# One transformer layer on eight cores: neighbourhood bias loaded into four buffers, and divisions, transposes and halo steps moved in the order of work

## The chip, the cores and the metric

The kernel runs on all 8 cores of one Trainium2 chip as one program. The time is that of the slowest core in device microseconds (us). Each core takes two prompts of 256 tokens (512 rows) and a strip of 256 sample rows (4 grid rows of 64), and the cores exchange nothing.

## The reference, cut to what matters

```python
# prompts (rows "P"): conditioning from c_ctx; sample (rows "O", own 256 plus one halo row each side): from c
h  = modulate(rmsnorm(x, g_mix_pre), sh1, sc1)
qa, ka, va, qb, kb, vb = project(h, w_in)
oa = ctx_self_attn(qa, ka, va, None)                  # prompts, 8 heads, softmax over 256 keys
ob = ctx_self_attn(qb, kb, vb, sink_b)                # prompts, 8 heads on 2 kv heads, with a sink
# sample: oa = neighborhood_attn(... rpb_a ...)       # 8x16 window with a bias table, plus 256 cached keys
#         ob = window_attn(rope_2d(qb), rope_2d(kb))  # +-128 keys, plus 256 cached keys, with a sink
x  = x + gt1 * rmsnorm(concat(rmsnorm(oa, g_a), rmsnorm(ob, g_b)) @ w_out, g_mix_post)
h  = modulate(rmsnorm(x, g_ffn_pre), sh2, sc2)
u  = conv3(h @ w_up)                                  # 3 taps along the tokens, so one halo token each side
x  = x + gt2 * rmsnorm((silu(gate) * val) @ w_down, g_ffn_post)
```

## The kernel before, in words

**Order of the work.** `schedule()` (L157) writes one list of steps by hand. Each engine's program walks the same list and issues its own part of each step, so every engine meets its steps in list order, and semaphores join them. The steps that matter:

- `nq`, `nr`, `nx`: sum of squares, root, and scaling of one 128-row tile for a norm (VectorE or ScalarE, ScalarE, VectorE). `tp` and `t2` transpose the scaled tile on TensorE, and VectorE or ScalarE evicts it. `mod` applies scale and shift to eight chunks (VectorE).
- `qk u`: scores of unit u (TensorE) and their exponential into `PT` (ScalarE, L915). `pv u`: values and row sums (TensorE, L650 or L679).
- `fin n`: the division of pair n. ScalarE takes Ln and Exp of the sums (L931 or L933, then L936), VectorE multiplies into `OT` (L1150), GpSimd squares `OT` into `sq` (L1334).
- `gn g`: the group norm after four pairs: ones-matmul over `sq` (TensorE, L712), Ln and Exp into `rg` (ScalarE, L943, L946), four products into `OTnP` or `OTnO` (VectorE, L1170).
- `wo`, `woA`: output projection (L723). `yg`, `rs`, `res`: its norm, gate and residual. `m2P`: the second modulation for three prompt tiles (L1012).
- `cm`, `gt`, `gr`: conditioning matmuls on a 1 MB piece of `w_mod` (L580) and a small transpose of the gate.
- `hy`, `hs`, `hx`, `hh`: the two halo rows of the FFN: their output projection (L736), two sums over partitions (L743), residual and norm on tiny tiles (L1200 to L1231). `up u`: the first three channel blocks of the up projection, for the 512 prompt columns.

**Stages.** First norms and projections of the prompts. Then the prompts' attention: 16 units (one pair of heads each, 8 pairs for two prompts), in slots that `attn()` (L133) writes: slot k holds `qk k`, `pv k-2`, `fin k-2` and at times a `gn`. Between the slots' own steps stands the sample's work: norms of its six tiles in slots 1 to 9 (`more`), its projections from slot 7 on (`wp`). `pv k` writes the bank that `fin k-2` has read. Then the sample's attention: pairs 4 to 7 (window heads), each in four units, then pairs 0 to 3 (neighbourhood heads) in five units c0, c1, u1, u2, u3; beside them the prompts' output projection, with `t2` for tiles 0 to 2 and `m2P`. Then the tail: output projection of tiles 3 to 5, the halo, `up 0` to `up 2`. Last the FFN: 44 channel blocks up (L687), the taps on ScalarE, VectorE and GpSimd, and the down projection (L776).

**The neighbourhood bias.** Units u1 to u3 of pair i start with a matmul that adds the bias tile `HB` (L614): 128 x 2 x 1161 in bf16, loaded and cast from `nabias` by GpSimd's queue (`load_hb`, L1260). There are two buffers (L419). Pairs 0 and 1 are loaded at the end of the prompts' attention. Pair 2's load waits for `qk` of pair 0's u3, pair 3's for that of pair 1.

**GpSimd's queue.** Every load that casts goes through it, in the order of the list: two `w_mod` pieces early, `w_out`, then a `w_mod` piece after each `cm` or `gt` (pieces 8 to 11 in this stretch), the bias tiles, and `wu` (w_up) tiles, two each at `fin` 18, 20, 21, 22, 23. Four more go at `hy`, the rest in the FFN. `wu7` to `wu9` lie where `hT_W`, the sample's transposed input, lay before.

Of the kernel before, what the change touches and what calls it, by code (L numbers as in the profile page):

```python
# [6 lines left out]
BF16 = mybir.dt.bfloat16  # L7
# [13 lines left out]
HBW = 1161  # L21
# [74 lines left out]
NUP = 16  # L96
# [60 lines left out]
def schedule():  # L157
    s = norm(0) + [("nq", 1), ("nr", 1), ("nx", 1), ("tp", 0)] + norm(2) + [("tp", 1)] + norm(3) + [("tp", 2), ("wc", 2), ("tp", 3)]
    s += [("cm", 2), ("cm", 3), ("cm", 0), ("cm", 1), ("mod", 0, 0)]
    s += [("kv", t) for t in range(4)] + [("K", t) for t in range(4)]  # L160
    for c in range(4):
        s += [("qa", c), ("KT", c)]
    s += [("V", t) for t in range(4)]

    more = {k: [("qb", k)] for k in range(4)}
    for j in range(6):
        for d, x in ((1, ("nq", 4 + j)), (2, ("nr", 4 + j)), (3, ("nx", 4 + j)), (4, ("tp", 4 + j))):
            more.setdefault(j + d, []).insert(0, x)
    more[6].append(("mod", 1, 0))
    more[9].append(("mod", 1, 1))  # L170
    wp = [("kaW", c, 0) for c in range(4)] + [("gt", 4)] + [("kaW", c, 1) for c in range(4)] + [("gt", 5)]

    for x in (("qbO", 0), ("qbO", 1), ("kbW", 0), ("kbW", 1)):
        wp += [x, ("qaO", sum(y[0] == "qaO" for y in wp))]
    wp += [("gr", 0), ("qbO", 2), ("vbW",), ("qbO", 3), ("cm", 6), ("vx",)]
    wp += [("vaW", t) for t in range(3)] + [("cm", 7)] + [("vaW", t) for t in range(3, 6)]
    pa = attn(0, NUP)
    done = 0
    for k, st in enumerate(pa):
        s += st + more.get(k, [])  # L180
        if k >= 7:
            upto = (k - 6) * len(wp) // (len(pa) - 7)
            s += wp[done:upto]
            done = upto


    ends = [k + 2 for k in range(len(UNITS_O)) if last_of_pair(NUP + k)]
    more = {9: [("cm", 8)], 19: [("cm", 9)], 29: [("gt", 10)], ends[6] + 2: [("gt", 11)], ends[6] + 3: [("gr", 1)]}
    for y in range(3):
        more.setdefault(ends[2 * y], []).append(("wo", y, 0))  # L190
        k = ends[2 * y + 1]
        for d, x in ((0, [("wo", y, 1)]), (2, [("rs", y)]), (3, [("res", y), ("nq", 10 + y)]), (5, [("nr", 10 + y)]), (6, [("nx", 10 + y)]),
                     (7 if y < 2 else 8, [("t2", y)] + ([("m2P", 0)] if y == 1 else []))):
            more.setdefault(k + d, []).extend(x)
    oa = attn(NUP, NUP + len(UNITS_O))
    for k, st in enumerate(oa[:-1]):
        s += st + more.pop(k, [])
    assert not more, more

    s += [("wo", 3, 0), ("yg", 3, 0), ("m2P", 1)] + oa[-1] + [("wo", 3, 1), ("yg", 3, 1), ("woA", 4, 0), ("woA", 4, 1), ("rs", 3), ("res", 3), ("nq", 13)]  # L200
    s += [("wo", 4, 0), ("yg", 4, 0), ("wo", 4, 1), ("yg", 4, 1), ("nr", 13), ("nx", 13), ("wo", 5, 0), ("yg", 5, 0), ("rs", 4), ("res", 4)]
    s += [("wo", 5, 1), ("t2", 3), ("nq", 14), ("yg", 5, 1), ("nr", 14), ("nx", 14), ("rs", 5), ("res", 5), ("hy",), ("nq", 15), ("up", 0), ("up", 1)]
    s += [("nr", 15), ("nx", 15), ("t2", 4), ("up", 2), ("hs", 0), ("hx",), ("t2", 5), ("hs", 1), ("hh",)]
    return s


# [82 lines left out]
def emit(nc, plan):  # L289
# [9 lines left out]
    def sem(name):  # L299
        return Sem(nc, name, plan)  # L300
# [9 lines left out]
    l_wm = [sem("l_wm%d" % i) for i in range(4)]  # L310
    l_wst = [sem("l_wst%d" % i) for i in range(2)]
    l_w = {k: sem("l_w" + k) for k in ("ka", "qa", "va", "kv", "qb")}
    l_hb = [sem("l_hb%d" % i) for i in range(2)]
    l_wu = [sem("l_wu%d" % i) for i in range(NWU)]
    l_gate = [sem("l_gate%d" % i) for i in range(2)]
    s_k, s_kv, s_v = sem("s_k"), sem("s_kv"), sem("s_v")
# [28 lines left out]
    R1, R2, END = 55936, 113280, 229312  # L345
# [71 lines left out]
    kbf = [kb_.take("kbf%d" % i, [128, 640], BF16) for i in range(4)]  # L417
    hb_ = Arena(nc, tail, tail + 9344)
    HB = [hb_.take("HB%d" % i, [128, 2, HBW], BF16) for i in range(2)]  # L419
    h2_ = Arena(nc, tail + 9344, tail + 9344 + 12352)  # L420
    h2T = h2_.take("h2T", [128, 8, NH2], BF16)
    sw_ = Arena(nc, tail + 9344 + 12352, END)
# [55 lines left out]
    def tensor_program():  # L478
# [105 lines left out]
        def scores(st):  # L584
            u = st[1]
            s, i, part = unit_of(u)
            b = BANKS[st]
            kc = i if i < 4 else 4
            if s < 2:
                if u == 0:  # L590
                    for t in range(4):
                        pe.wait_ge(act_ev if EV[("KT", t)] == "act" else dve_ev, ("KT", t))
                if 4 <= u < 8:
                    pe.wait_ge(act_ev if EV[("qb", i - 4)] == "act" else dve_ev, ("qb", i - 4))
                for k2 in range(2):
                    for p in range(2):
                        lo = 64 * p
                        ins = pe.e.matmul(ps[b[p]][:, k2 * 256:(k2 + 1) * 256], lhsT=KT_P[lo:lo + 64, kc, s * 256 + k2 * 128:s * 256 + (k2 + 1) * 128],  # L598
                                          rhs=QT_P[lo:lo + 64, i, s * 256:(s + 1) * 256], start=True, stop=True)
                ins.then_inc(pe_qk.h, pe_qk.tick(u))  # L600
                return
            width, runs = oa_segs(part)
            if u == NUP:
                pe.wait_ge(l_ckv, "all")
                for c in range(4):
                    pe.wait_ge(act_ev if EV[("qaO", c)] == "act" else dve_ev, ("qaO", c))
                    for g in range(2):
                        pe.wait_ge(act_ev if EV[("kaW", c, g)] == "act" else dve_ev, ("kaW", c, g))
                pe.wait_ge(pool_rope, "end")
            if part[0] == "u":  # L610
                pe.wait_ge(l_hb[i % 2], i)
                o = {"u1": 0, "u2": 452, "u3": 903}[part]
                for p in range(2):
                    pe.e.matmul(ps[b[p]][:, 0:width], lhsT=identb[:], rhs=HB[i % 2][:, p, o:o + width], start=True, stop=False, skip_group_check=True)  # L614
            if part[0] == "b":
                pe.wait_ge(l_swm, "all")
                o = {"b1": 0, "b2": 388}[part]
                for p in range(2):
                    pe.e.matmul(ps[b[p]][:, 0:width], lhsT=identb[:], rhs=SWM[:, o:o + width], start=True, stop=False, skip_group_check=True)
            for n, (src, t, q0, q1, off) in enumerate(runs):  # L620
                for p in range(2):
                    hs = slice(64 * p, 64 * p + 64)
                    flags = dict(start=(part[0] == "c"), stop=(n == len(runs) - 1), skip_group_check=True)
                    if src == "X":
                        ins = pe.e.matmul(ps[b[p]][0:2, off:off + 2], lhsT=KB_W[hs, 0:NKB:NKB - 1], rhs=QT_O[hs, i, 0:NO:NO - 1], **flags)
                        continue
                    if src == "C":
                        k_ = KT_C[hs, kc, t * 128:(t + 1) * 128]
                    elif src == "W":
                        k_ = KT_W[hs, i, t * 128:(t + 1) * 128]  # L630
                    else:
                        k_ = KB_W[hs, 1 + t * 128:129 + t * 128]
                    ins = pe.e.matmul(ps[b[p]][:, off:off + q1 - q0], lhsT=k_, rhs=QT_O[hs, i, q0:q1], **flags)  # L633
            ins.then_inc(pe_qk.h, pe_qk.tick(u))
# [613 lines left out]
    def gpsimd_program():  # L1248
# [9 lines left out]
            pool.e.dma_start(out=rows_4k(w_s[k], 4 if k == "kv" else 2), in_=src.rearrange("k p n -> p k n")).then_inc(l_w[k].h, l_w[k].tick("all", 16))  # L1258

        def load_hb(i):  # L1260
            pool.e.dma_start(out=HB[i % 2][:].rearrange("p h n -> p (h n)"), in_=di["nabias"].ap()[i]).then_inc(l_hb[i % 2].h, l_hb[i % 2].tick(i, 16))

        def load_up(g):
            pool.e.dma_start(out=wu[g % NWU][:].rearrange("p k v n -> p (k v n)"), in_=wup_v[g]).then_inc(l_wu[g % NWU].h, l_wu[g % NWU].tick(g, 16))  # L1264
# [21 lines left out]
        for st in SCHED:  # L1286
# [17 lines left out]
            elif st == ("qk", 0):  # L1304

                pool.wait_ge(pe_pj, ("KT", 3))
                pool.e.dma_start(out=SWM[:], in_=di["swmask"].ap()).then_inc(l_swm.h, l_swm.tick("all", 16))
            elif k == "qk" and st[1] >= NUP and unit_of(st[1])[1:] in ((0, "u3"), (1, "u3")):
                pool.wait_ge(pe_qk, st[1])
                load_hb(unit_of(st[1])[1] + 2)  # L1310
            elif k == "gt" and st[1] < 6 or k == "cm" and st[1] >= 6:
                pool.wait_ge(pe_cm, st)
                load_mod(st[1] + 2)
# [12 lines left out]
            elif k == "fin":  # L1326
# [8 lines left out]
                if n == NUP - 1:  # L1335
# [1 line left out]
                    pool.wait_ge(pe_qk, NUP - 1)  # L1337
                    load_hb(0)
                    load_hb(1)
                if n in (NUP + 2, NUP + 4, NUP + 5, NUP + 6, NUP + 7):  # L1340
                    pool.wait_ge(pe_pj, LAST_PROJ)
                    for _ in range(2):
                        load_up(nwu)
                        nwu += 1
            elif k == "hy":
                while nwu < 10:
                    load_up(nwu)
                    nwu += 1

                pool.wait_ge(pe_halo, "y")  # L1350
                for g in range(10, NWU):
                    load_up(g)
# [232 lines left out]
```

## Time and profile before

| what | us |
|---|---|
| median of 3 runs | 429.12 (426.22 to 429.42) |
| the profiled execution, own time | 428.09 |
| its span, slowest core (core 7) | 426.6 |
| spans of the eight cores | 421.5 to 426.6 |
| TensorE busy on core 7 | 354.0 (83%) |
| VectorE, ScalarE, GpSimd busy | 222.7, 182.4, 113.0 |

The span runs from the first to the last instruction of a core, and the profiled execution's own time is 1.5 us above it. Busy time of TensorE counts pipelined matmuls, so it is no measure of how near the engine is to its peak. PEclk is the clock that TensorE was granted, 1.00 for 2.4 GHz and 0.50 for 1.2 GHz.

### The profile page before, as it was taken

The page shows a single profiled execution, that of the slowest core. Times are in us where ns is not written, and L with a number is a line of the kernel's source. Part 1 is how long each engine was busy: PE and PEld are TensorE (multiplying, and loading weights), DVE is VectorE, ACT ScalarE, POOL GpSimd, SP SyncE. Part 2 cuts the span into 40 slices and gives each one's busy share as a digit, 9 for nine tenths or more (in the row PEclk, how much of TensorE's full clock was granted, in tenths as well). Part 3 has the DMA queues.
Part 4 walks back from the last instruction along what each step waited for, and adds up shares of the span by engine and source line. Part 5 has one row for each costly group of instructions (what it writes and reads, how often), then busy time and mean ns, then how long its engine had stood idle before and what let it go on. Part 6 is the DMA issues. An engine that isn't in the chain of part 4 may idle for free.

```text
span 426.6 us, 7510 instructions; the slowest of 8 cores (421.5 to 426.6 us)
## 1 busy us (share of the span) xinstructions
PE 354.0 (83%) x2700; PEld 194.3 (46%) x2700; DVE 222.7 (52%) x404; ACT 182.4 (43%) x327; POOL 113.0 (26%) x141
## 2 busy tenths in 40 slices
PE   0221898967698899997598979999999999999995
PEld 0221543443355545453244446665555555444442
DVE  0221321587543532767237848877877777333322
ACT  2620032573245327665244657555555555132111
POOL 8020212231226420213030203655443333300000
PEclk9999999968799999999559889999999999999999
DMA  7999999998366899999998295799996000011121
GB/s 182 261 179 163 165 209 231 299 156 139 51 130 95 118 201 171 168 153 132 167 147 160 35 212 102 113 157 167 169 171 116 2 2 0 2 49 50 51 77 72
DMA packets 22116, 55.67 MB, mean 131 GB/s; under 512 B 1824, under 2 KB 3264, under 8 KB 21824
## 3 DMA queue, kind: packets, MB, share of 16 engines
q0 software_dynamic: 16000, 42.07, 61.2%
q1 hardware_dynamic: 5520, 11.03, 8.2%
q10 hardware_dynamic: 560, 2.10, 1.7%
q8 instruction: 22, 0.36, 0.3%
q14 instruction: 14, 0.11, 0.1%
HBM read 88.32 MB, written 5.78 MB: 221 GB/s over the span
## 4 chain that ended last, share of the span: by engine, by line
PE 66%; DMA 14%; DVE 7%; ACT 5%; issue 5%; POOL 1%; another core or an unknown queue 0%; ACTq 0%; DVEq 0%; POOLq 0%
PE pp L687 27%; PE pp L776 13%; PE pp L524 13%; DMA wka<-w_a 10%; DMA HB<-nabias 4%; PE pp L679 3%; PE pp L723 3%; PE pp L633 2%; ACT PT L915 1%; PE pp L580 1%; DVE OTnP L1170 1%; PE pp L614 1%; PE pp L598 1%; POOL wm L1255 1%; PE pp L516 1%
## 5 line engine op out<-in xcount | busy, mean ns | idle before, releaser
L687 PE MATMUL pp<-h2T,wu 128*128 128x260 bf16 (+1 forms) x704 | 118.8, 332 | 2.6 <-DVE h2T L1231 1.6
L687 PEld LDWEIGHTS pp<-h2T,wu 128*128 128x128 bf16 x704 | 69.5, 99 | 50.8 <-issue 4.9
L970 ACT ACTIVATE ta<-pp,cst_s 128x772 f32<-128x772 f32 x44 | 43.6, 993 | 49.5 <-PE pp L687 49.4
L915 ACT ACTIVATE PT<-pp 128x516 bf16<-128x516 f32 (+5 forms) x52 | 41.6, 813 | 52.8 <-PE pp L598 26.8
L1356 POOL TENSOR_TENSOR aT<-ta,ta 128x772 bf16<-128x772 f32 x22 | 40.1, 1823 | 75.7 <-DVE ta L1240 56.3
L776 PE MATMUL pp<-wd,aT 128*128 128x512 bf16 x264 | 57.1, 379 | 0.2 <-POOL aT L1356 0.2
L1237 DVE SCALAR_TENSOR_TENSOR ta<-pp,cst_s,ta 128x771 f32<-128x771 f32 x44 | 44.9, 1019 | 21.2 <-ACT ta L970 21.1
L1240 DVE SCALAR_TENSOR_TENSOR ta<-pp,cst_s,ta 128x771 f32<-128x771 f32 x44 | 44.9, 1021 | 4.6
L1334 POOL TENSOR_TENSOR sq<-OT 128x256 bf16<-128x256 f32 (+1 forms) x23 | 18.6, 807 | 87.7 <-DVE OT L1150 87.6
L776 PEld LDWEIGHTS pp<-wd,aT 128*128 128x128 bf16 x264 | 25.8, 98 | 31.4 <-issue 0.5
L516 PE MATMUL pp<-identb,xn 128*128 128x128 bf16 x128 | 12.8, 259 | 27.1 <-DVE xn L1009 27.1
L1150 DVE TENSOR_TENSOR OT<-pp,Rb 128x256 f32<-128x256 f32 (+1 forms) x24 | 10.1, 422 | 30.4 <-ACT Rb L936 28.3
L872 ACT ACTIVATE fyjunk<-pp 128x512 bf16<-128x512 f32 x12 | 7.2, 597 | 43.5 <-PE pp L776 43.5
L516 PEld LDWEIGHTS pp<-identb,xn 128*128 128x128 bf16 x128 | 9.8, 116 | 30.6 <-issue 30.2
L580 PE MATMUL pp<-sT,wm 128*128 128x2 bf16 x384 | 11.7, 164 | 14.1 <-DMA wm<-w_mod 10.6
L973 ACT ACTIVATE ta<-ta 128x772 f32<-128x772 f32 x22 | 18.5, 839 | 3.1 <-DVE ta L1240 3.0
L524 PE MATMUL pp<-hT_W,wka 128*128 128x384 bf16 x64 | 15.0, 400 | 4.3 <-DVE hT_W L1012 2.8
L1042 DVE TENSOR_TENSOR fytmp<-pp,Gbc 128x512 f32<-128x512 f32 x12 | 8.2, 687 | 19.9 <-ACT fyjunk L872 19.6
L580 PEld LDWEIGHTS pp<-sT,wm 128*128 128x128 bf16 x384 | 11.1, 100 | 16.4 <-issue 15.6
L1264 POOL DMA_DIRECT2D wu<-w_up x22 | 12.9, 592 | 19.9 <-PE pp L736 19.9
L1255 POOL DMA_DIRECT2D wm<-w_mod x11 | 8.6, 780 | 26.4 <-PE pp L580 22.2
L723 PE MATMUL pp<-wo,OTnP 128*128 128x512 bf16 x64 | 15.3, 380 | 0.0
(192 smaller groups left out, 475.7 us busy)
## 6 DMA issues: line engine op xcount, KB each, us to landing
wm<-w_mod POOLq DMA_DIRECT2D x11, 1024.0 KB, 25.1
wu<-w_up POOLq DMA_DIRECT2D x22, 512.0 KB, 14.0
wd<-w_down POOLq DMA_DIRECT2D x11, 512.0 KB, 15.9
HB<-nabias POOLq DMA_DIRECT2D x4, 580.5 KB, 17.8
xws<-xw POOLq DMA_DIRECT2D x4, 512.0 KB, 73.3
wo<-w_out POOLq DMA_DIRECT2D x1, 2048.0 KB, 22.4
Gbc<-gscr SPq DMA_DIRECT2D x2, 1024.0 KB, 12.1
y_p<-xP SPq DMA_DIRECT2D x8, 256.0 KB, 2.1
```

What stands on the lines that cost most here:

```text
L516: ins = pe.e.transpose(out=psb[b][:, o * 128:o * 128 + p], in_=xn[i % 2][0:p, kc * 128:(kc + 1) * 128], identity=identb[0:p, 0:p])
L524: ins = pe.e.matmul(pb, lhsT=lhsT(kc), rhs=rhs(kc), start=(kc == 0), stop=(kc == 7))
L580: ins = pe.e.matmul(ps[BANKS[st][0]][:, o:o + 2], lhsT=wm[mod_slot(jc)][:, kc, ct * 128:(ct + 1) * 128], rhs=sT[:, kc, :], start=(kc == 0) ...
L687: ins = pe.e.matmul(pu[:, lo:hi], lhsT=wu[g % NWU][:, kc, gv, :], rhs=h2T[:, kc, lo:hi], start=(kc == 0), stop=(kc == 7))
L723: ins = pe.e.matmul(ps[b], lhsT=o_, rhs=wo[:, c, hf * 512:(hf + 1) * 512], start=(c == order[0]), stop=(c == order[7]))
L776: ins = pe.e.matmul(pd[:, hf * 512:(hf + 1) * 512], lhsT=aT[:, g, c0:c0 + 128], rhs=wd[:, g, hf * 512:(hf + 1) * 512], start=(g == 0), sto ...
L915: act.e.activation(out=PT[u % 4][:, :, 0:width], in_=src, func=AF.Exp).then_inc(act_attn.h, act_attn.tick(("exp", u)))
L970: act.e.activation(out=ta[g % 2][gv][:], in_=pp[UP_PP[u % 4]][:, 0:NH2], func=AF.Identity, bias=cbT[:, ch:ch + 1], scale=cwT[:, ch, 1:2]). ...
L1237: dve.e.scalar_tensor_tensor(out=t_[:, 1:NH2], in0=pu[:, 0:NH2 - 1], scalar=cwT[:, ch, 0:1], in1=t_[:, 1:NH2], op0=ALU.mult, op1=ALU.add). ...
L1240: dve.e.scalar_tensor_tensor(out=t_[:, 0:NH2 - 1], in0=pu[:, 1:NH2], scalar=cwT[:, ch, 2:3], in1=t_[:, 0:NH2 - 1], op0=ALU.mult, op1=ALU.a ...
L1334: pool.e.tensor_tensor(out=sq[:, n % 4, 0:w], in0=o_, in1=o_, op=ALU.mult).then_inc(pool_sq.h, pool_sq.tick(n))
L1356: pool.e.tensor_tensor(out=aT[:, g, :], in0=ta[g % 2][0][:], in1=ta[g % 2][1][:], op=ALU.mult).then_inc(pool_a.h, pool_a.tick(g))
```

## The change

Four things change, all in the order of steps or the place of a buffer. No arithmetic changes.

1. In the prompts' attention a slot's `fin` comes behind its `gn` and its sample steps from `more`, on every engine.
2. There are four `HB` buffers with a semaphore each. The new two lie in the last 12 KB of the weights' region (where `hT_W` lay and where `wu7` to `wu9` come later). Pairs 2 and 3 are loaded at `fin` 16. The loads of `wu7` to `wu9` move to `gn` 5, behind the last `qk`.
3. `t2 0` and `t2 1` come one slot later, `m2P 0` two slots later, `m2P 1` ahead of the last `fin` and `gn`.
4. In the tail the halo steps are spread between other steps: `hy` ahead of `yg 5 1`, `hs 0` behind `up 0`, `hx` ahead of `up 1`, `hs 1` and `hh` ahead of `up 2` and `t2 5`.

```diff
     for k, st in enumerate(pa):
-        s += st + more.get(k, [])
+
+        s += [x for x in st if x[0] != "fin"] + more.get(k, []) + [x for x in st if x[0] == "fin"]
...
         for d, x in ((0, [("wo", y, 1)]), (2, [("rs", y)]), (3, [("res", y), ("nq", 10 + y)]), (5, [("nr", 10 + y)]), (6, [("nx", 10 + y)]),
-                     (7 if y < 2 else 8, [("t2", y)] + ([("m2P", 0)] if y == 1 else []))):
+                     (8, [("t2", y)]), (9, [("m2P", y - 1)] if y else [])):
...
-    s += [("wo", 3, 0), ("yg", 3, 0), ("m2P", 1)] + oa[-1] + [("wo", 3, 1), ("yg", 3, 1), ("woA", 4, 0), ("woA", 4, 1), ("rs", 3), ("res", 3), ("nq", 13)]
+    s += [("wo", 3, 0), ("yg", 3, 0)] + oa[-1] + [("wo", 3, 1), ("yg", 3, 1), ("woA", 4, 0), ("woA", 4, 1), ("rs", 3), ("res", 3), ("nq", 13)]
     s += [("wo", 4, 0), ("yg", 4, 0), ("wo", 4, 1), ("yg", 4, 1), ("nr", 13), ("nx", 13), ("wo", 5, 0), ("yg", 5, 0), ("rs", 4), ("res", 4)]
-    s += [("wo", 5, 1), ("t2", 3), ("nq", 14), ("yg", 5, 1), ("nr", 14), ("nx", 14), ("rs", 5), ("res", 5), ("hy",), ("nq", 15), ("up", 0), ("up", 1)]
-    s += [("nr", 15), ("nx", 15), ("t2", 4), ("up", 2), ("hs", 0), ("hx",), ("t2", 5), ("hs", 1), ("hh",)]
+    s += [("wo", 5, 1), ("t2", 3), ("nq", 14), ("hy",), ("yg", 5, 1), ("nr", 14), ("nx", 14), ("rs", 5), ("up", 0), ("hs", 0), ("res", 5), ("nq", 15), ("hx",)]
+    s += [("up", 1), ("nr", 15), ("nx", 15), ("t2", 4), ("hs", 1), ("hh",), ("up", 2), ("t2", 5)]
...
+    hb2_ = Arena(nc, R1 + 16384 + 7 * 4096, R2)
+    HB += [hb2_.take("HB%d" % i, [128, 2, HBW], BF16) for i in range(2, 4)]
...
-                pe.wait_ge(l_hb[i % 2], i)
+                pe.wait_ge(l_hb[i], "all")
...
-            elif k == "qk" and st[1] >= NUP and unit_of(st[1])[1:] in ((0, "u3"), (1, "u3")):
-                pool.wait_ge(pe_qk, st[1])
-                load_hb(unit_of(st[1])[1] + 2)
...
-                if n in (NUP + 2, NUP + 4, NUP + 5, NUP + 6, NUP + 7):
+                if n == NUP:
+
                     pool.wait_ge(pe_pj, LAST_PROJ)
-                    for _ in range(2):
+                    load_hb(2)
+                    load_hb(3)
+                if n in (NUP + 2, NUP + 4, NUP + 5, NUP + 6):
+                    for _ in range(2 if n < NUP + 6 else 1):
                         load_up(nwu)
                         nwu += 1
-            elif k == "hy":
+            elif st == ("gn", 5):
+                pool.wait_ge(pe_qk, NUP + len(UNITS_O) - 1)
                 while nwu < 10:
                     load_up(nwu)
                     nwu += 1
+            elif k == "hy":
```

## Rows read from the trace of the kernel before

**Rows 1.** The page: granted clock in 40 slices, and the chain's shares.
```profile
PEclk9999999968799999999559889999999999999999
...
PE 66%; DMA 14%; DVE 7%; ACT 5%; issue 5%; POOL 1%; another core or an unknown queue 0%; ACTq 0%; DVEq 0%; POOLq 0%
```

**Rows 2.** Spans and mean granted clock of two of the cores.
```profile
core 3: 421.5 us, clock 0.971
...
core 7: 426.6 us, clock 0.948
```

**Rows 3.** Chain that ended last, 180 to 255 us: start, length, what.
```profile
190.09 16.71 DMA HB<-nabias
```

**Rows 4.** Timeline of TensorE, sample's attention: start, length, form, idle before and releaser.
```profile
181.66 0.61 PE L516 MATMUL pp<-identb,xn 128*128 128x128 bf16 x8 [0.76 <-DVE xn L1009]
...
184.61 0.55 PE L614 MATMUL pp<-HB,identb 128*128 128x452 bf16 x2
...
192.68 0.55 PE L614 MATMUL pp<-HB,identb 128*128 128x452 bf16 x2
...
196.77 0.61 PE L516 MATMUL pp<-identb,xn 128*128 128x128 bf16 x8 [1.39 <-DVE xn L1009]
...
206.93 0.91 PE L614 MATMUL pp<-HB,identb 128*128 128x452 bf16 x2 [5.34 <-DMA HB<-nabias]
...
219.89 1.01 PE L580 MATMUL pp<-sT,wm 128*128 128x2 bf16 x32
...
225.25 1.90 PE L723 MATMUL pp<-wo,OTnP 128*128 128x512 bf16 x8
```

**Rows 5.** Stretches: PE, PEld, DVE, ACT, POOL busy, clock, DMA share, GB/s.
```profile
160.00:185.00 25.00, 23.46 (x258) 12.05 (x258) 12.15 (x27) 15.42 (x30) 3.90 (x7) 1.00 1.07 169
190.00:195.00 5.00, 4.70 (x44) 2.07 (x44) 4.72 (x11) 3.21 (x7) 1.72 (x4) 1.00 0.74 104
205.00:210.00 5.00, 3.07 (x20) 0.97 (x20) 0.00 (x0) 0.92 (x1) 0.00 (x0) 0.50 1.04 175
254.00:360.00 106.00, 106.00 (x648) 63.32 (x647) 83.31 (x83) 58.09 (x64) 46.71 (x39) 0.99 0.63 105
```

**Rows 6.** The queue's w_mod piece 11: issue to landing, and GpSimd's timeline.
```profile
wm<-w_mod POOLq DMA_DIRECT2D x1, 1024.0 KB, 11.7
```
```profile
166.06 0.61 POOL L1334 TENSOR_TENSOR sq<-OT 128x258 bf16<-128x258 f32 x1 [11.51 <-DVE OT L1150]
...
189.28 0.81 POOL L1255 DMA_DIRECT2D wm<-w_mod  x1 [3.87 <-PE pp L633]
```

**Rows 7.** Timelines in the prompts' attention: TensorE, then VectorE, ScalarE, GpSimd.
```profile
107.81 1.46 PE L524 MATMUL pp<-hT_W,wka 128*128 128x384 bf16 x8 [1.52 <-DVE hT_W L989]
```
```profile
94.80 1.67 DVE L1170 SCALAR_TENSOR_TENSOR OTnP<-OT,cst_s,rg 128x256 bf16<-128x256 f32 x4 [0.67 <-ACT rg L946]
...
105.98 0.42 DVE L1150 TENSOR_TENSOR OT<-pp,Rb 128x256 f32<-128x256 f32 x1 [1.76 <-ACT Rb L936]
...
113.40 2.42 DVE L1012 TENSOR_SCALAR hT_W<-hT_W,AB 128x384 bf16<-128x384 bf16 x8 [0.49 <-ACT hT_W L838]
```
```profile
111.40 0.47 ACT L931 ACTIVATE Rb<-pp,esT 128x256 f32<-128x256 f32 x1
...
112.28 1.01 ACT L838 ACTIVATE hT_W<-pp 128x1024 bf16<-128x1024 bf16 x1
```
```profile
90.61 1.46 POOL L1334 TENSOR_TENSOR sq<-OT 128x256 bf16<-128x256 f32 x1 [1.63 <-DVE OT L1150]
```

**Rows 8.** Timeline of TensorE in the tail.
```profile
232.38 5.34 PE L723 MATMUL pp<-wo,OTnO 128*128 128x512 bf16 x24 [0.66 <-DVE OTnO L1170]
...
240.97 5.30 PE L687 MATMUL pp<-h2T,wu 128*128 128x512 bf16 x16 [0.92 <-DVE h2T L1195]
...
250.28 0.35 PE L743 MATMUL pp<-hss,ones 128*128 128x2 f32 x2 [1.10 <-DVE hjunk L1219]
252.29 3.93 PE L687 MATMUL pp<-h2T,wu 128*128 128x260 bf16 x19 [1.65 <-DVE h2T L1231]
```

More of the change, by code:

```diff
@@ L312, in emit @@
     l_w = {k: sem("l_w" + k) for k in ("ka", "qa", "va", "kv", "qb")}
-    l_hb = [sem("l_hb%d" % i) for i in range(2)]
+    l_hb = [sem("l_hb%d" % i) for i in range(4)]
     l_wu = [sem("l_wu%d" % i) for i in range(NWU)]
@@ L610, in scores @@
             if part[0] == "u":
-                pe.wait_ge(l_hb[i % 2], i)
+                pe.wait_ge(l_hb[i], "all")
                 o = {"u1": 0, "u2": 452, "u3": 903}[part]
                 for p in range(2):
-                    pe.e.matmul(ps[b[p]][:, 0:width], lhsT=identb[:], rhs=HB[i % 2][:, p, o:o + width], start=True, stop=False, skip_group_check=True)
+                    pe.e.matmul(ps[b[p]][:, 0:width], lhsT=identb[:], rhs=HB[i][:, p, o:o + width], start=True, stop=False, skip_group_check=True)
             if part[0] == "b":
@@ L1260, in load_hb @@
         def load_hb(i):
-            pool.e.dma_start(out=HB[i % 2][:].rearrange("p h n -> p (h n)"), in_=di["nabias"].ap()[i]).then_inc(l_hb[i % 2].h, l_hb[i % 2].tick(i, 16))
+            pool.e.dma_start(out=HB[i][:].rearrange("p h n -> p (h n)"), in_=di["nabias"].ap()[i]).then_inc(l_hb[i].h, l_hb[i].tick("all", 16))
         def load_up(g):
```

## The prediction

> **What bounds the kernel now.** I read the page first, then the cores, the chain of waits, and the timelines of the stretches that the change touches. The page's chain is two thirds TensorE, but 14% of it is DMA, and its row of granted clocks has two dips: one around slices 8 to 10 (the prompts' attention), one in slices 19 and 20 [rows 1]. The cores differ by 5 us, and the slowest, core 7, also has the lower clock [rows 2]. All that follows is read on core 7.
>
> The second dip has a plain cause. The chain goes through one bias load: issued at 190.09, landed 16.71 us later [rows 3]. TensorE has nothing to do for 5.34 us before it starts pair 2 at 206.93 [rows 4]. After that idle time the granted clock is 0.50, that is 1.2 GHz, where it had been 1.00 before [rows 5], and pairs 2 and 3 run at that clock until the projection at 225.25 [rows 4]. The load is late because the DMA engines are busy all the time between 160 and 185 (share 1.07) [rows 5] and it stands behind a 1 MB piece of w_mod issued at 189.28 [rows 6]. It can't be issued earlier, as its buffer is freed by pair 0's last scores.
>
> The FFN is bound by TensorE (106.00 of 106.00 us busy, clock 0.99) [rows 5]. Neither its work nor that of the down projection changes, and I count both at nothing. The loads that they need have room: the DMA share there is 0.63 [rows 5].
>
> **The change, part by part, on core 7.**
>
> *A. Bias loads.* Pairs 2 and 3 are now loaded behind `fin` 16, whose square is at 166.06 [rows 6]. Each bias tile is 580 KB as written. The queue moves 169 GB/s between 160 and 185 [rows 5], so the two take 2 x 0.594 MB / 169 GB/s = 7.0 us. Even behind all that was issued before they are there some 20 us before 201.6, when TensorE wants them. The idle 5.34 us go: **-5.3 us**. Bounds: 0 (if they were late again) and -5.3.
>
> *B. The clock behind it.* Pairs 2 and 3 take 225.25 - 206.93 = 18.3 us at the half clock [rows 4]. The same work at full clock: pair 0 takes 192.68 - 184.61 = 8.1 with a projection of 1.9 in it, so 6.2; pair 1 runs from 192.68 to 201.6, less the projection and a wait of 1.39, so 5.6 [rows 4]. Two small transposes that stand only in pair 3 add about 0.5. Sum 12.3, so **-6.0 us**. Bounds: 0 (the dip comes elsewhere) and -6.0. I take the full gain, as between 160 and 185 the engine is busy for 23.5 of 25 us in the same kind of work and the clock stays at 1.00 [rows 5]. The Trainium skill ("TensorE: Matmul & The Clock Gate", "What's actually happening") puts it so that half rate is the default state and activity releases it; with that rule, closing the gap keeps the clock up, and the trace agrees (0.50 behind the gap, 1.00 in the busy stretch).
>
> *C. `t2 0` and `t2 1` one slot later.* TensorE waits 0.76 and 1.39 us for `xn` there [rows 4]. A slot is over 1 us of scores and values, so `xn` has been written when TensorE comes. **-2.1 us**. Bounds: 0 and -2.1. `m2P 0` two slots later moves only VectorE work that nobody needs before the FFN.
>
> *D. The tail.* `m2P 1` (eight operations) leaves the place ahead of `gn` 5's products. TensorE's wait of 0.66 for `OTnO` goes [rows 8]; as `m2P 1` now stands ahead of the last `fin`, it delays that by about 0.3. VectorE then runs ahead, and most of the 0.92 that `up 0` waits goes too. At the end TensorE waits 1.10 for the halo's second sum and 1.65 for the halo columns [rows 8]. With the halo's steps spread between, the last thing before the FFN is `t2 5` and its two evictions, so a wait of about 1.5 stays in place of 2.75. Sum 0.66 - 0.3 + 0.7 + 1.25 = **-2.3 us**. What hides the halo's tiny operations now is `up 0` to `up 2`, 5.30 us for the first two [rows 8]. If `hs 0` or `hs 1` must wait for VectorE, whose list now has `hy` ahead of `yg 5 1`, `up 1` or `up 2` waits behind it on TensorE, and up to 2 us of this are gone. Bounds: 0 and -3.5.
>
> *E. `fin` behind the slot's sample work.* What goes: `kaW 3 0` waits 1.52 us for VectorE's eviction of a transpose, and that stood behind a division which itself waited 1.76 for ScalarE's Exp [rows 7]; with the division behind it, the eviction comes as soon as TensorE is done, -1.5. ScalarE's last transpose eviction starts at 112.28, behind an Ln begun at 111.40 and an Exp; without them it starts about 0.7 earlier, limited by TensorE's transpose, and so do the modulation at 113.40 and the `kaW` behind it, -0.7 [rows 7]. What comes: `gn` 0 now stands right behind `fin` 3 on VectorE. Before, the time from the product of pair 3 (the square starts at 90.61) to `gn` 0's products at 94.80 was 4.2 us, and VectorE did 2.7 us of norm work in it [rows 7]. Now it waits through the chain with nothing in front: square, ones-matmul, Ln, Exp. The square is 0.61 with VectorE idle [rows 6] and 1.46 beside its work [rows 7]; the rest I estimate at 2.2 from 4.2 less the longer square and the division that stood before it on ScalarE. So 2.8 us idle, where the old order left 0.67 before `gn` 0 [rows 7] and about 1.1 before `fin` 4. The division of pair 4 and the wait for that of pair 1 leave the way, -0.75. Net +0.3, between -0.9 and +1.9. Of pairs 5 to 15 I count nothing: `pv k` needs `fin k-2` a whole slot later. Sum -1.5 - 0.7 + 0.3, and as a slot's gain can be lost in the next slot's wait, I take **-1.8 us**. Bounds: +2 and -5 (the clock dip of this stage might shrink with it).
>
> One rule bears on the square. The Trainium skill ("SBUF — State Buffer", "Who interferes with whom") says that a VectorE instruction with two SBUF inputs contends with a GpSimd one that reads SBUF; by it, a square run while VectorE waits takes the short time, and E's net stays +0.3, where a square of 1.46 would make it +1.1. The rows of 0.61 and 1.46 agree with it.
>
> *F. What is behind the bias loads in the queue.* The loads for pairs 2 and 3 now stand ahead of w_mod pieces 10 and 11 and of `wu0` to `wu5`. TensorE is in order, and a late piece 11 would stop it at `gt 11`, with all of pair 3 behind. Piece 11 was issued at 189.28 and landed 11.7 us later, at 201.0 [rows 6]. 7.0 us later is 208.0; but the engines were partly idle between 190 and 195 (share 0.74) [rows 5], and that is filled now, and piece 11, with others around it, moves at the 169 GB/s of the full queue, 6.2 us and not 11.7. So it lands between 202.5 and 208, nearest 204.5. `gt 11` was at 219.89 [rows 4]; less 5.3, less 2.1, and less the part of B up to there (13.0 us of the 18.3, so 4.2) it is at 208.3. Both move alike with E. **0**, bounds 0 and +2. `wu7` to `wu9` come behind the last scores and are wanted by blocks 14 to 19, over 30 us into the FFN: 0.
>
> **Sum.** 5.3 + 6.0 + 2.1 + 2.3 + 1.8 = 17.5 us off the span of 426.6, so 409.1. The profiled execution's own time is 428.09, 1.5 us above its span, so the forecast is **410.6 us**. It is a little below the median of the runs shown, 429.12, so against that median the gain may read 1 us larger. Other cores lose at least the same 5 us wait, but those with the better clock have less of B to win, so the cores should come closer together.
>
> **Rivals.**
> 1. *The clock gives nothing back.* The wait goes, but 1.2 GHz comes up in another place, say in the prompts' attention or at the head of the FFN. For it: the row of clocks already has a dip where no load is waited for. Against: the busy stretch at 1.00. Time: 410.6 + 6.0 = 416.6, with E at its worst 420.4.
> 2. *The queue passes the wait on.* Piece 10 or 11 is late and TensorE stops at `gt 10` or `gt 11`. If the two loads went at the 104 GB/s of the window with the lowest rate, they took 11.4 us and piece 11 landed at 212.4, 4 us late, with a few us of half clock behind: 410.6 + 4 + 3 = 417.6. The Trainium skill ("DMA: Bandwidth & Descriptors", "Two DMAs through the same engine are not ordered") says that descriptors of one queue start in order, which is why a load put in front delays all behind it.
> 3. *The prompts' stage goes slow.* The other side. `gn` 0 leaves TensorE idle for over 3 us at about 95, behind the idle times that this stage has already, and the clock falls to 0.50 and stays there through the sample's projections. Each us of work at full clock becomes two. To lose 17.5 us it takes 17.5 us of full-clock work, a stretch of some 35 us at 0.50. If it went on until the sample's attention at 160 it would be 30 us or more: 410.6 + 30 = 441. Against: the dip of this stage in the old trace ends by itself as soon as the `kaW` matmuls come.
> 4. *The new buffers win nothing.* The loads are issued early but land late since the queue is full all the time: then only C, D and E are left, 428.1 - 6.2 = 421.9. Against: 7 us of transfer against 35 us of lead.
> 5. *More than the sum.* The first clock dip goes as well: some 4 us more, 406.6.
>
> **How the numbers follow.** Forecast, with its own spread of 407.5 to 414.5: 0.62. Rival 1: 0.14. Rival 2: 0.10. Rival 3: 0.03, rival 4: 0.03, rival 5: 0.08. The range takes in rivals 1, 2 and most of 5: 405 to 419. One per cent, 4.3 us, is about what a measurement of this kernel can tell from no change. Slower by over 1% is rival 3 alone, 0.03; within 1% is the upper part of rivals 4 and 1, 0.03; faster 0.94.
>
> **What would show it.** In the changed trace: no wait of TensorE for `HB`, and the bias loads issued by 170 (A). Clock 1.00 from 160 to the tail (B). No wait at `t2 0`, `t2 1` (C). Tail: no wait for `OTnO`, and the last wait ahead of the FFN due to evictions of `t2 5`, not to the halo columns (D). No wait at `kaW 3 0`, and a wait of VectorE of near 3 us ahead of `gn` 0's products (E). No wait of TensorE for a w_mod piece (F). It is wrong if TensorE stops for `wm`, if half clock shows between 160 and 225, or if the prompts' attention ends later than before.

## The result, and the profile after

The changed kernel takes 411.35 us (median of 4 runs), the kernel before 428.31 us beside it on the same chip (429.12 in the runs shown first). The ratio is 0.960, with an interval of 0.953 to 0.966. The forecast was 410.6 us, a gain of 17.5 us. One run of the four and some in the experiments were disturbed (one die at a lower clock); the medians in us hold them (without it the changed kernel's is 410.69), the ratios do not.

The page of the changed kernel, which is that of core 0, with the rows that answer to [rows 1], and two of its cores:

```profile
PEclk9999998995889999999999899999999999999999
...
PE 71%; DMA 11%; DVE 7%; issue 4%; ACT 4%; POOL 1%; another core or an unknown queue 0%; DVEq 0%; ACTq 0%; POOLq 0%
```
```profile
core 0: 410.4 us, clock 0.970
...
core 7: 408.7 us, clock 0.976
```

The second dip of the clock, in the sample's attention, is gone: from 160 to 223 us the mean granted clock is 1.00 on all eight cores. The first, now in slices 10 to 12 counted from 1, is still there (the prediction counted slices from 0), so rival 5 did not come. Core 7, on which the sum was made, went from 426.6 to 408.7 us, where 409.1 was forecast. Core 0 is now the slowest. Its attention for the prompts starts over 2 us later than core 7's, before the first step that the change touches: 2.4 us at the scores of one early unit, 83.81 against 81.40.

What follows is core 7 of the changed kernel. TensorE's timeline, to be held against [rows 4, 8]:

```profile
178.38 0.61 PE L519 MATMUL pp<-identb,xn 128*128 128x128 bf16 x8 [0.36 <-DVE xn L1012]
...
192.71 0.61 PE L519 MATMUL pp<-identb,xn 128*128 128x128 bf16 x8 [0.29 <-DVE xn L1012]
...
203.81 0.30 PE L682 MATMUL pp<-PT,V_C 128*64 128x258 bf16 x2 [1.09 <-DVE OT L1153]
...
212.00 0.61 PE L715 MATMUL pp<-sq,onesb 128*128 128x258 bf16 x4 [1.31 <-DVE sq L1159]
...
224.22 2.76 PE L690 MATMUL pp<-h2T,wu 128*128 128x512 bf16 x8 [0.86 <-DVE h2T L1198]
...
234.42 5.78 PE L690 MATMUL pp<-h2T,wu 128*128 128x260 bf16 x30 [1.86 <-ACT h2T L965]
```

The first two rows are `t2 0` and `t2 1`, whose waits shrank but did not go. No row waits for `HB`. The last row is the head of the FFN, 17.9 us earlier than 252.29. The time from there to the end is 174.3 us in both kernels, so all of the gain lies ahead of the FFN. The window in which the kernel before had 0.50 [rows 5] reads now, in the same columns:

```profile
205.00:210.00 5.00, 5.00 (x86) 3.32 (x85) 2.29 (x9) 2.34 (x4) 2.08 (x4) 1.00 1.05 170
```

The loads, in GpSimd's timeline, and from issue to landing:

```profile
162.98 1.13 POOL L1264 DMA_DIRECT2D HB<-nabias  x2
...
185.22 0.81 POOL L1258 DMA_DIRECT2D wm<-w_mod  x1 [4.73 <-PE pp L583]
```
```profile
HB<-nabias POOLq DMA_DIRECT2D x2, 580.5 KB, 18.8
...
wm<-w_mod POOLq DMA_DIRECT2D x1, 1024.0 KB, 18.7
```

The 18.8 is the median of two loads: pair 2's tile lands at about 180 (17.0 us after its issue) and pair 3's at about 184 (20.6), 16 and 18 us ahead of use. Piece 11 of w_mod lands at 185.22 + 18.7 = 203.9, where 11.7 us sufficed before [rows 6], and TensorE reads it here:

```profile
205.28 0.95 PE L583 MATMUL pp<-sT,wm 128*128 128x2 bf16 x32
```

So 1.4 us of margin are left, and 1.3 to 3.5 us over the eight cores. Piece 10 lands at 191.1 and is read at 198.67, a margin of 7.6 us. The prompts' attention, against [rows 7], TensorE and then VectorE:

```profile
92.16 1.01 PE L715 MATMUL pp<-sq,onesb 128*128 128x256 bf16 x4 [2.61 <-POOL sq L1334]
...
99.30 4.18 PE L527 MATMUL pp<-hT_W,wka 128*128 128x384 bf16 x16 [0.48 <-DVE hT_W L1015]
...
104.74 2.76 PE L527 MATMUL pp<-hT_W,wka 128*128 128x384 bf16 x16
...
111.47 4.84 PE L527 MATMUL pp<-hT_W,wka 128*128 128x384 bf16 x16 [1.75 <-DVE hT_W L1015]
```
```profile
94.58 1.68 DVE L1173 SCALAR_TENSOR_TENSOR OTnP<-OT,cst_s,rg 128x256 bf16<-128x256 f32 x4 [3.32 <-ACT rg L949]
```

The row of 104.74 holds 16 matmuls without a break; the wait of 1.52 in its middle is gone. In exchange TensorE waits 2.61 us at 92.16 and VectorE 3.32 at 94.58, both for `gn` 0's chain.

### The profile page after: what moved, and what is told of

Its sections match the earlier page's. It is cut to its first block, busy times and chain, and to the rows that moved or that the text cites. A ratio compares the mean times of both kernels' runs of the same rounds, so it can differ in the third digit from the quotient of the medians.

```text
span 410.4 us, 7505 instructions; the slowest of 8 cores (406.4 to 410.4 us)
## 1 busy us (share of the span) xinstructions
PE 345.8 (84%) x2700; PEld 191.3 (47%) x2700; DVE 221.1 (54%) x404; ACT 182.1 (44%) x327; POOL 111.4 (27%) x141
## 4 chain that ended last, share of the span: by engine, by line
PE 71%; DMA 11%; DVE 7%; issue 4%; ACT 4%; POOL 1%; another core or an unknown queue 0%; DVEq 0%; ACTq 0%; POOLq 0%
PE pp L690 27%; PE pp L527 14%; PE pp L779 14%; DMA wka<-w_a 11%; PE pp L726 4%; PE pp L682 3%; PE pp L636 2%; PE pp L583 2%; ACT PT L918 2%; PE pp L519 1%; DVE OTnP L1173 1%; PE pp L601 1%; PE pp L653 1%; DVE OT L1153 1%; DVE xn L1012 1%
## 5 line engine op out<-in xcount | busy, mean ns | idle before, releaser
L690 PE MATMUL pp<-h2T,wu 128*128 128x260 bf16 (+1 forms) x704 | 117.2, 329 | 2.7 <-ACT h2T L965 1.9
L1334 POOL TENSOR_TENSOR sq<-OT 128x256 bf16<-128x256 f32 (+1 forms) x23 | 17.1, 742 | 82.6 <-DVE OT L1153 82.5
```

The lines of the kernel that those rows point to most:

```text
L690: ins = pe.e.matmul(pu[:, lo:hi], lhsT=wu[g % NWU][:, kc, gv, :], rhs=h2T[:, kc, lo:hi], start=(kc == 0), stop=(kc == 7))
```

## The experiments

All ratios are to the kernel before, run in turn with each kernel on the same chip. That kernel took 428.9 us beside x_bias, x_all_but_bias, x_junk and x_fin, and 426.3 us beside the others, so two experiments are to be compared by their ratios and not by their us. A gain in us below is the ratio's.

**x_bias: the four buffers and their earlier loads alone.**

```diff
+    HB += [hb2_.take("HB%d" % i, [128, 2, HBW], BF16) for i in range(2, 4)]
...
+                if n == NUP:
+
                     pool.wait_ge(pe_pj, LAST_PROJ)
+                    load_hb(2)
+                    load_hb(3)
```

> The kernel before with the four bias buffers and their earlier loads alone. My theory (A and B are the bulk): TensorE's wait of 5.3 us for the bias goes, and pairs 2 and 3 run at the full clock, another 6 us, so about 11 us faster, 417 us, and on core 7 clock 1.00 between 200 and 225. Rival 1 (the clock gives nothing back): 5.3 us faster, 423. Rival 2 (the queue passes the wait on): TensorE waits for a w_mod piece at gt 11, and less than 8 us come off.

419.20 us, ratio 0.979 (0.976 to 0.982): 9 us. On core 7, from the issue of the first bias load to the head of the FFN, 101.0 us became 91.0; over the eight cores the median of that stretch went from 98.0 to 90.2. TensorE waits for neither `HB` nor `wm` on any core. The clock is 1.00 through pair 2 and the first part of pair 3, but not to the end of pair 3, which lasts until 215.86:

```profile
200.00:207.00 7.00, 7.00 (x102) 3.87 (x100) 5.37 (x14) 4.58 (x10) 1.69 (x3) 1.00 1.09 177
207.00:212.00 5.00, 3.92 (x65) 2.00 (x64) 2.58 (x6) 3.67 (x8) 1.67 (x2) 1.00 1.05 168
212.00:225.00 13.00, 11.84 (x79) 6.21 (x79) 8.29 (x23) 4.89 (x14) 1.59 (x3) 0.87 1.02 164
```

(The columns are those of [rows 5].) From 213 to 215 the clock was 0.50, and pair 3 took 8.36 us up to the projection, where the changed kernel takes 6.92. The clock of 1.00 between 200 and 225 that was expected came on four cores; on the other four (2, 3, 4 and 7) the mean was 0.93, and it is these whose stretch is 91.0 us and not 89.3. The last wait before it fell, 1.08 us for a division, is in the changed kernel too (1.09 at 203.81) and no slow clock follows there; why it fell here is not shown. So rival 2 falls for this part, and rival 1 for most of it: slow clock of some 1.7 us comes back at another place. The gain of 9 us is 2 under the 11 of A and B for this reason, and because the other cores had less to win than core 7.

**x_all_but_bias: the rest of the change, with the old buffers.**

```diff
-    HB += [hb2_.take("HB%d" % i, [128, 2, HBW], BF16) for i in range(2, 4)]
...
+            elif k == "qk" and st[1] >= NUP and unit_of(st[1])[1:] in ((0, "u3"), (1, "u3")):
+                pool.wait_ge(pe_qk, st[1])
+                load_hb(unit_of(st[1])[1] + 2)
```

> All of the change but the bias buffers (two buffers and late loads as before). My theory: the prompts' attention gives some 3.6 us, the tail and the transposes 2 us, but the bias loads are issued behind scores that come earlier while the queue stays full, so TensorE's wait for them grows by most of what the prompts' stage gave; 2 to 5 us faster than before, 424 to 427. Rival (the parts simply add): after's 17 us less x_bias's 11, so 6 us faster, 423.

423.51 us, ratio 0.988 (0.983 to 0.992): 5.4 us, between the two. The two halves give 2.1% and 1.3%, together 3.4%, and the whole change 4.0%. Of the rest, some 3 us (no more than the intervals leave open), 1.8 us is in the wait for the bias: the cores wait 5.3 to 9.3 us for it in this kernel, 7.5 in the mean, where it was 4.7 to 7.0, 5.7 in the mean, before. TensorE's waits on core 5:

```profile
PE pp L614 <- DMA HB<-nabias: 9.3, 2, 5.1
```

Part of the work that comes earlier, while the load cannot, turns into waiting for it.

**x_junk and x_junk2: the late load kept, the idle time taken away.** Both add matmuls whose result the bias matmul overwrites.

```diff
+                if (i, part) == (2, "u1"):
+                    pe.wait_ge(l_wo, "all")
+                    for _ in range(20):
+                        pe.e.matmul(ps[b[0]][:, 0:512], lhsT=identb[:], rhs=wo[:, 0, 0:512], start=True, stop=True, skip_group_check=True)
                 pe.wait_ge(l_hb[i % 2], i)
```

> The kernel before with 20 matmuls of no use on TensorE in front of pair 2's bias matmul, where it waits for the load; their result is overwritten. It keeps the late load and takes away the idle time alone. My theory (the clock falls because TensorE is idle): the granted clock stays at 1.00 through pairs 2 and 3, and 4 to 6 us come off though the load lands when it did; about 424. Rival (the clock falls for another reason, or the load sets the time in any case): no difference, 428 to 429, with 0.50 at 207 to 225 as before.

428.63 us, ratio 1.000 (0.998 to 1.002). The time was as the rival said, but the trace shows why: the wait moved to pair 3. Pair 3's bias matmul on core 1, then on core 3:

```profile
212.29 0.54 PE L618 MATMUL pp<-HB,identb 128*128 128x452 bf16 x2 [2.23 <-DMA HB<-nabias]
```
```profile
215.57 0.91 PE L618 MATMUL pp<-HB,identb 128*128 128x452 bf16 x2 [4.34 <-DMA HB<-nabias]
```

And the clock in the next window, again core 1 and core 3:

```profile
215.00:220.00 5.00, 4.95 (x70) 2.89 (x67) 1.87 (x6) 1.71 (x4) 0.22 (x1) 1.00 1.05 168
```
```profile
215.00:220.00 5.00, 4.43 (x46) 1.75 (x47) 0.00 (x0) 1.85 (x2) 1.39 (x3) 0.50 1.05 166
```

One program, two cores: the one that idled less kept 2.4 GHz and had a span of 419.4 us, the other fell to 1.2 GHz and had 426.5.

x_junk2 fills pair 3's wait as well (17 matmuls).

> The kernel before with matmuls of no use in front of pair 2's and pair 3's bias matmuls (20 and 17; their result is overwritten). x_junk moved the wait to pair 3, and there the cores that waited 2.2 us kept the clock at 1.00 while those that waited 3.8 us and more fell to 0.50. My theory (idle time makes the clock fall): with both waits filled, no core has 0.50 between 195 and 225, the loads land as late as before, and 4 to 8 us come off against the kernel before, 422. Rival (the load alone sets the end): within 2 us of the kernel before.

423.59 us, ratio 0.994 (0.991 to 0.996): 2.8 us. All eight cores had clock 1.00 from 195 to 230, and all started the FFN 96.1 to 96.5 us after the first bias load was issued, where core 7 took 101.0 before. So the clock alone was worth 4.5 us on core 7, with the loads as late as ever. Pair 3's load still set its start: TensorE did 3.8 us of matmuls of no use in front of it and waited 0.2 more. The kernel's time fell by less, as the other cores had lost less (the median of the stretch went from 98.0 to 96.1).

**x_fin: the divisions behind the slot's work alone.**

```diff
-        s += st + more.get(k, [])
+        s += [x for x in st if x[0] != "fin"] + more.get(k, []) + [x for x in st if x[0] == "fin"]
```

> The kernel before with the divisions behind the slot's other work in the prompts' attention alone. My theory: the prompts' attention ends 3 to 4 us earlier on most cores (waits of 1.5 and 0.7 us gone, a wait of 2.6 us for the squares at gn 0 new), but the two late bias loads stand in a full queue, so TensorE waits longer for them; 1 to 3 us faster, 426. Rival (gn 0's new wait costs as much as the rest gives): no difference, 428, and the first bias load is issued at 151 as before.

425.99 us, ratio 0.993 (0.991 to 0.996): 2.8 us. The first bias load is issued at 147.4 in the median of the cores, where it was 150.5 before. The longer wait for the late loads that was expected did not come: the cores wait 3.9 to 6.8 us for them, 5.4 in the mean, where it was 5.7. So what the prompts' attention gives is kept almost whole even with the late loads.

**x_tail: the new order of the tail alone.** The diff is the last two lines of the change's third hunk.

> The kernel before with the tail's new order alone (halo steps spread; m2P 1 stays in its old place). My theory: from hy to the FFN 10.5 us in place of 11.7, the wait ahead of the FFN ends with t2 5's evictions, 1.2 us off the kernel, 427.5. Rival (what the halo steps lose is lost again as hy stands ahead of yg 5 1): no difference at all in that stretch.

423.04 us, ratio 0.992 (0.990 to 0.995): 3.2 us, more than theory or rival said. From the issue of the first bias load to the FFN the median core takes 96.7 us against 98.0, which is the 1.2 expected. The first bias load is issued 1.8 us earlier, but that is not the edit's doing: the last projection of the prompts' queries, ahead of every step that differs, already starts at 79.1 in the median of the cores and at 81.8 in the trace of the kernel before, and in x_junk2 it starts at 79.5. From there to the first bias load it is 69.4 us here and 68.8 before. So 1.2 of the 3.2 us are explained, and where the other 2.0 come from was not found. On core 7 the wait at the head of the FFN is 1.86 us for the evictions of `t2 5`, as foreseen.

**x_t2: `t2` and `m2P` alone.**

```diff
-                     (7 if y < 2 else 8, [("t2", y)] + ([("m2P", 0)] if y == 1 else []))):
+                     (8, [("t2", y)]), (9, [("m2P", y - 1)] if y else [])):
```

> The kernel before with t2 0, t2 1 and m2P in their new places alone. My theory: TensorE's waits of 0.8 and 1.4 us at t2 shrink to 0.4 and 0.3, but it then waits longer for pair 2's bias load, which lands when it did; so no difference that can be told, 0 to 1.5 us off, 427. Rival (the gains add as in the sum of the prediction): 2 us off.

425.51 us, ratio 0.998 (0.997 to 1.000): 0.8 us, hardly more than a measurement can tell. TensorE on core 7 still waits 5.8 us for the bias. Its wait for the last squares at `gn` 5 is 1.3 us, where it was 0.5.

**x_queue: `wu0` to `wu3` in front of w_mod pieces 10 and 11.**

```diff
                     load_hb(3)
+                    for _ in range(4):
+                        load_up(nwu)
+                        nwu += 1
-                if n in (NUP + 2, NUP + 4, NUP + 5, NUP + 6):
+                if n in (NUP + 5, NUP + 6):
```

> The changed kernel, with the loads of wu0 to wu3 moved up to fin 16 too, so that they stand ahead of w_mod pieces 10 and 11 (before, wu0 and wu1 stood ahead of piece 11 already). My theory (rival 2's mechanism is real, with a margin of under 2 us in the changed kernel): piece 11 lands 6 us later, at about 209, TensorE waits 3 to 5 us at gt 11 with the clock at 0.50 behind it if the wait is over 4, and the kernel is 3 to 7 us slower than the changed one, 416. Rival (the margin is large): no difference from 411.

415.58 us, ratio 0.975 (0.973 to 0.976), so 6.4 us slower than the changed kernel. Rival 2's mechanism exists, but for this run I had expected it at `gt 11`. TensorE stopped for piece 10, at `gt 10`:

```profile
201.67 0.99 PE L583 MATMUL pp<-sT,wm 128*128 128x2 bf16 x32 [3.26 <-DMA wm<-w_mod]
```
```profile
205.00:210.00 5.00, 4.63 (x34) 1.53 (x30) 1.90 (x4) 3.12 (x7) 1.67 (x2) 0.50 1.05 174
```

Piece 10, with 2 MB more in front, took 33.5 us from issue to landing, where it took 22.8 in the changed kernel. A wait of 3.3 us came of it, with 0.50 behind it in the window; the expectation had put the slow clock behind a wait of over 4. Piece 11 landed at 208.6 and was read at 210.76, for TensorE had been held up by then.

**v_fin3_ahead, v_gn_behind and v_both: what `gn` 0 costs.** Three versions of the changed kernel. The first puts pair 3's division back ahead of its slot's work. The second puts `gn` 0 behind the next slot's sample work. The third does both. The diff is the second's; `gn` 0 is the only group norm that it moves, as the later ones have no sample steps from `more` in their slots.

```diff
-        s += [x for x in st if x[0] != "fin"] + more.get(k, []) + [x for x in st if x[0] == "fin"]
+        s += [x for x in st if x[0] in ("qk", "pv")] + more.get(k, []) + [x for x in st if x[0] == "gn"] + [x for x in st if x[0] == "fin"]
```

> The changed kernel, with the division of pair 3 alone back ahead of its slot's work. Theory (that gn 0's wait comes from that division standing behind two norm operations): TensorE's wait for the squares shrinks from 2.6 to under 1 us, VectorE's wait ahead of gn 0 from 3.3 to about 1.5, 1.5 us faster than the changed kernel, 410. Rival: the wait for ScalarE's Exp comes back ahead of that division and nothing is won, 411.5.

406.70 us, ratio 0.954 (0.951 to 0.956), against 0.960 (0.953 to 0.966) of the changed kernel, so the two intervals still touch. TensorE's wait for the squares is 1.7 us, where under 1 was expected, VectorE's ahead of the products 1.9. From the last projection of the prompts' queries to the first bias load the median core takes 64.6 us, 0.9 less than the changed kernel.

> The changed kernel, and in the prompts' attention gn 0 stands behind the slot's sample work too (ahead of fin). Theory: the 3.3 us that VectorE waits for gn 0's chain, and the 1.7 us of its products, leave the way of the modulation and the kaW behind it; TensorE's wait of 2.6 us for the squares goes; the first bias load is issued 2 to 4 us earlier, 408. Rival (the products then delay the kaW evictions as much, or the clock dips elsewhere): within 1 us of the changed kernel, 411.

404.76 us, ratio 0.949 (0.946 to 0.951), so about 1.2% under the changed kernel, and the two intervals do not overlap. The stretch up to the first bias load is 61.4 us in the median, 4.1 less. VectorE no longer waits at `gn` 0, and the first `kaW` starts 5.3 us earlier than at 99.30 (2.3 us of that are there before `gn` 0: the transpose of the row at 87.98 in the changed kernel is at 85.67 here). TensorE, `gn` 0 and that `kaW`:

```profile
90.69 1.01 PE L715 MATMUL pp<-sq,onesb 128*128 128x256 bf16 x4 [1.33 <-POOL sq L1334]
...
94.00 3.91 PE L527 MATMUL pp<-hT_W,wka 128*128 128x384 bf16 x16
```

The square in front of it, at 89.09, takes 1.46 us, with VectorE at a sum of squares beside it.

> The changed kernel with pair 3's division ahead of its slot's work and gn 0 behind the next slot's. Theory: with gn 0 behind, the early division has little left to win: TensorE's wait for the squares at gn 0 (1.3 us in v_gn_behind) goes, 0.5 to 1.3 us faster than v_gn_behind, ratio to before 0.946. Rival: the division's wait for ScalarE costs VectorE as much, same as v_gn_behind, 0.9485.

404.25 us, ratio 0.949 (0.946 to 0.952). That is what the rival said: the early division adds nothing that the time shows once `gn` 0 is out of the way.

## Why the prediction came out right, and where its steps were off

The stretches of core 7, before and after, against the terms of the sum. Each is the difference of two starts in the timelines.

| stretch | before | after | gain | forecast |
|---|---|---|---|---|
| start to first bias load issued | 151.27 | 147.62 | 3.65 | E 1.8 |
| to pair 0's u1, and its pair | 41.41 | 41.00 | 0.4 | C |
| pair 1 to pair 2 | 14.25 | 7.65 | 6.6 | A 5.3, C (together 2.1) |
| pair 2 to the projection of tile 3 | 18.32 | 12.52 | 5.8 | B 6.0 |
| to the loads at `hy` | 15.34 | 15.12 | 0.2 | D |
| `hy` to the FFN | 11.70 | 10.51 | 1.2 | D (together 2.3) |
| FFN to the end | 174.3 | 174.3 | 0 | 0 |

**A and B** came to 11.1 us together, where 11.3 were forecast: A's 5.3 are the wait that is gone, and 5.8 are what pairs 2 and 3 got shorter. x_bias shows that the earlier loads do this. The step that failed is the split, 5.3 us for late loads and 6.0 for the clock. It had one late load. There is a second behind it, for pair 3, hidden while TensorE ran at half clock, and the trace of the kernel before has it: issue, time to landing, and start of pair 3.

```profile
198.36 0.53 POOL L1261 DMA_DIRECT2D HB<-nabias  x1 [2.77 <-PE pp L633]
```
```profile
HB<-nabias POOLq DMA_DIRECT2D x1, 580.5 KB, 17.0
```
```profile
215.59 0.93 PE L614 MATMUL pp<-HB,identb 128*128 128x452 bf16 x2
```

It landed at 215.4, 0.2 us ahead of use. At full clock pair 2 takes 5.6 us, so TensorE would have come for it at 212.5 and waited 2.8 us more. Cores with a better clock did: core 1 of the kernel before waits 3.45 us at pair 2 and 3.58 at pair 3. x_junk2 measures the split on core 7. At full clock the loads were late by 8.3 us together (4.3 us of filled time at pair 2, 4.0 at pair 3 with the last 0.2 of waiting), not 5.3, and the slow clock cost 4.5, not 6.0. (They come to more than 11.1, since waiting for pair 3's tile also covers the 1.1 us that TensorE otherwise waits there for a division, and since it is another run.) The forecast of the sum did not depend on the split: it is the length of this stretch less its length at full clock with the loads there.

**C** was sized a little high. Its step that failed is "`xn` has been written when TensorE comes": 0.36 and 0.29 us of waiting stay at the transposes, so the waits shrank by 1.5 us of 2.1 (the stretches give 1.7). With the old loads x_t2 gained 0.8, with `m2P 1` in its new place too.

**D** gave 1.4 of 2.3. Two steps failed. The first is "it delays that by about 0.3" for `m2P 1`: the wait at `gn` 5 went from 0.50 to 1.31 us. The second is "most of the 0.92 that `up 0` waits goes too": 0.86 stay. The wait ahead of the FFN is 1.86 where 1.5 was said. These waits make 0.8 of the 1.4; the other 0.6 are in no wait that the rows show.

**E** was undersized, 1.8 for 3.65 on core 7. The two waits that were to go went as forecast: 1.52 at `kaW 3 0`, and 2.44 became 1.75 ahead of the `kaW` from 113.93. VectorE waits 3.3 us at `gn` 0, not 2.8, and still the first `kaW` starts 0.2 earlier, where 0.3 later was said. So the `kaW` from 113.93 starts at 111.47, 2.5 earlier. Another 1.2 comes behind it: this projection takes 4.84 us and not 5.28 (both partly at half clock; at full clock it is the 2.76 of the row of 104.74), a wait of 0.2 for an eviction behind `gn` 1 is gone, and one for the gate's row at the end of the stage went from 1.91 to 1.39. The steps that failed are "of pairs 5 to 15 I count nothing" and the discount for gains lost between slots. `gn` 1 and `gn` 2 also stand ahead of a division now, but no run shows that this is the cause. From the last projection of the prompts' queries to the first bias load the median core takes 68.8 to 69.6 us in the six traces with the old order and 65.5 to 65.8 in the four with the new one, so E is 3.0 to 4.1 us in the median of the cores. (The "2.7 us of norm work" in E's working are 2.2 in the trace; the sum does not use them.)

**F** held in its sign, 0 us: no wait for `wm`. Its margin did not hold. Forecast were a landing at 204.5 and a reading at 208.3, 3.8 us apart; with the 3.65 us of E off both, that is 200.9 and 204.7. They came at 203.9 and 205.28, 1.4 us apart. The step that failed is "6.2 us and not 11.7": with loads in front the piece took 18.7 us from its issue. x_queue shows that the rival's stop comes with 2 MB more in front, at piece 10.

"Other cores lose at least the same 5 us wait" was nearly so: they wait 4.7 to 7.0 us for the two loads together.

Rival 3, the slow prompts' stage, did not come: the clock in 85 to 160 was 0.89 to 0.95 on the eight cores before and 0.89 to 0.93 after. Rival 4 did not either: the bias tiles landed 16 and 18 us ahead of use.

The errors of C, D and E cancel: 3.1 us came where 4.4 were forecast for C and D, 3.65 where 1.8 were for E. That the total is nearer than its parts is luck in these three.

## What to carry to other kernels

A wait for a load costs its length and what the clock does behind it, and filling the wait with other work gives the clock back but may only uncover the next late load. So look for all loads that wait for the same kind of buffer before pricing the first. When a load is moved forward in a full queue, price each load that it passes by the landing times, not by its own transfer: here piece 11 had 1.4 us of margin left and piece 10 had 7.6, and 2 MB more in front of piece 10 cost the kernel 6 us. A step that is moved to shorten one queue may put two steps of one chain next to each other, as the last division and the group norm here; putting the group norm behind the slot's sample work won another 1.2%. And read more than one core: core 7 alone did not show the second late load as a wait, core 1 did.

## What the runs showed of the hardware

The same GpSimd square took 0.61 us with VectorE idle and 1.46 beside VectorE's work. The Trainium skill ("SBUF — State Buffer", "Who interferes with whom") says that a VectorE instruction with two SBUF inputs and a GpSimd one that reads SBUF contend; the square of pair 3 ran in the short time in the changed kernel (0.61 us at 91.40), where VectorE stood waiting, and in the long one in v_gn_behind (1.46 at 89.09), and the trace agrees.

A 1 MB piece of w_mod took 11.7 us to land with the queue nearly empty ahead of it, and 18.7 to 33.5 with other loads in front. With the queue full, the engines moved 155 to 193 GB/s in each of core 7's 5 us windows from 185 to 235, where the old order had one of 104 [rows 5].
